# A decoder step on one core: the cached pages' TensorE work, in front of or behind the V matmuls of a turn

### What does this kernel compute?

```python
def peer(h, w_q, subkeys, u, v):            # per block of 128 tokens
        q = (xb @ w_q).reshape(PEER_BLOCK, PEER_HEADS, 2, PEER_HALF)
        s = jnp.einsum('thpc,hpnc->thpn', q, subkeys)
        ...                                 # top 16 of 128 on two sides, top 16 of their sums: e, best
        g = jax.nn.softmax(best, axis=-1).reshape(PEER_BLOCK, PEER_HEADS * PEER_TOPK)
        a = jax.nn.gelu(jnp.einsum('td,tkd->tk', xb, u[e]), approximate=False)
        return jnp.einsum('tk,tkd->td', (g * a).astype(xb.dtype), v[e])

def key_nope(lat, w_uk, g_kn_nope):         # keys of the cached rows
    return rmsnorm(jnp.einsum('...c,chd->...hd', lat, w_uk), g_kn_nope)
```

### Which lines change?

On TensorE the three pieces of page work of a turn (second key half of the page before, transposes of the page after, projection and first key half) leave `background`, which runs in front of the V matmuls (`expert_turn`), and run behind them. The programs of the other engines are as before.

```diff
@@ background(t) of TensorE @@
-                if t - 1 in page_turn:
-                    project_half(*page_turn[t - 1], 1)
-                if t + 1 in page_turn:
-                    turn_page(*page_turn[t + 1])
-                if t in page_turn:
-                    project_page(*page_turn[t])
...
+            def page_work(t):
+                if t - 1 in page_turn:
+                    project_half(*page_turn[t - 1], 1)
+                if t + 1 in page_turn:
+                    turn_page(*page_turn[t + 1])
+                if t in page_turn:
+                    project_page(*page_turn[t])
+
             for t in range(FIRST, TURNS):
                 background(t)
                 if t >= 0:
                     expert_turn(t)
+                page_work(t)
```

### What did one profiled run look like?

One profiled execution on the slowest core, in us unless ns is written; L12 is line 12 of the kernel. 1 busy time (PEld: TensorE's weight loads), 2 busy tenths in 40 slices (PEclk: granted clock), 3 DMA queues, 4 the chain that ended last, 5 costly groups with the idle time before them and its releaser, 6 DMA issues.

```text
span 3883.8 us, 39442 instructions
## 1 busy us (share of the span) xinstructions
PE 2997.2 (77%) x11275; PEld 1295.6 (33%) x11275; DVE 2328.2 (60%) x6463; ACT 1044.7 (27%) x4465; POOL 1205.0 (31%) x1061
## 2 busy tenths in 40 slices
PE   8866777598788897697897977988966575576757
PEld 1134444344334342343443423443421131112411
DVE  0144343588877677667776756677776545555464
ACT  0012122144334342143343432433421111111111
POOL 0000000143333333243333433434334444524442
PEclk9977787799899998898998998999987877768775
DMA  9910000499999899899999998999989999989996
GB/s 313 339 62 3 3 1 26 172 398 386 367 372 381 349 382 362 341 410 367 412 402 342 399 398 357 412 376 409 409 349 396 422 421 405 421 241 389 421 419 199
DMA packets 217304, 1265.23 MB, mean 326 GB/s; under 512 B 22867, under 2 KB 44132, under 8 KB 77283
## 3 DMA queue, kind: packets, MB, share of 16 engines
q0 software_dynamic: 150016, 1090.59, 70.5%
q1 hardware_dynamic: 67069, 172.12, 12.0%
HBM read 1259.28 MB, written 3.79 MB: 325 GB/s over the span
## 4 chain that ended last, share of the span: by engine, by line
PE 46%; DMA 24%; DVE 16%; issue 6%; ACT 4%; POOL 2%; SPq 1%; DVEq 0%; another core or an unknown queue 0%; POOLq 0%; ACTq 0%; PEldq 0%
PE bank L990 17%; DMA ring<-in_uv,work 14%; PE bank L730 7%; PE bank L842 5%; DMA mod_mix<-in_uv,work 4%; PE bank L581 4%; DMA big<-in_uv,work 4%; DVE ring L1685 2%; PE bank L747 2%; ACT work L1235 2%; PE bank L682 1%; PE bank L626 1%; POOL ring L1266 1%; PE bank L718 1%; PE bank L659 1%
## 5 line engine op out<-in xcount | busy, mean ns | idle before, releaser
L990 PE MATMUL bank<-ring,work 128*64 128x512 f32 (+1 forms) x2112 | 943.6, 723 | 306.7 <-ACT work L1235 303.4
L1266 POOL DMA_INDIRECT ring<-in_uv,work x528 | 600.3, 1137 | 946.0 <-PE bank L990 843.7
L1685 DVE CUSTOM_DVE_ANT_0 ring<-ring,mod_smp 128x1024 f32<-128x1024 f32 x512 | 621.6, 1223 | 292.9 <-DMA ring<-in_uv,work 292.2
L1266 POOL DMA_INDIRECT big<-in_uv,work x264 | 304.2, 1152 | 1193.1 <-DVE work L1581 751.3
L730 PE MATMUL bank<-big 128*128 128x512 f32 x1024 | 523.1, 634 | 0.0
L1235 ACT ACTIVATE work<-small,work 128x64 f32<-128x64 f32 (+1 forms) x1056 | 308.9, 339 | 758.2 <-DVE work L1696 667.8
L990 PE MATMUL bank<-big,work 128*64 128x512 f32 (+1 forms) x1056 | 336.0, 741 | 171.4 <-ACT work L1235 171.4
L990 PE MATMUL bank<-work 128*64 128x512 f32 (+1 forms) x528 | 316.3, 729 | 182.4 <-ACT work L1235 182.4
L990 PEld LDWEIGHTS bank<-ring,work 128*64 128x64 f32 (+1 forms) x2112 | 215.0, 154 | 685.0 <-ACT work L1235 415.0
L1685 DVE CUSTOM_DVE_ANT_0 big<-big,mod_smp 128x1024 f32<-128x1024 f32 x256 | 309.4, 1223 | 128.2 <-DMA big<-in_uv,work 126.3
L1222 ACT ACTIVATE work<-work 128x2 f32<-128x2 f32 (+1 forms) x528 | 106.2, 201 | 997.3 <-DVE work L1685 985.3
(11 more groups left out here) (264 smaller groups left out, 3720.3 us busy)
## 6 DMA issues: line engine op xcount, KB each, us to landing
big<-in_wk SPq DMA_DIRECT2D x48, 1152.0 KB
big<-in_w_ada SPq DMA_DIRECT2D x24, 2048.0 KB, 8.4
work<-in_cache_mla SPq DMA_DIRECT2D x104, 160.0 KB
ring<-in_uv,work POOLq DMA_INDIRECT x528
big<-in_uv,work POOLq DMA_INDIRECT x264
ring<-in_w_mla_out SPq DMA_DIRECT2D x1, 4096.0 KB, 21.1
big<-in_w_mla_out SPq DMA_DIRECT2D x4, 1024.0 KB, 11.7
mod_smp<-in_cache_mla SPq DMA_DIRECT2D x24, 160.0 KB
```

Of the source, the lines that this page charges most:

```text
L990: last = mm(out, diag[0:rows, t % 2, j, 0:min(m, HALF)], s[0:rows, D + half * 512:D + (half + 1) * 512], start=(k == 0 and (n < S0 or j == ...
L1266: pool.indirect_dma_start(slot[g % SLOTS][0:m, :], None, T["uv"].rearrange("l e d -> (l e) d"), bass.IndirectOffsetOnAxis(index[0:m, k * G ...
L1685: dve.tensor_tensor_reduce(u, u, hb[0:m, :], 1.0, 0.0, ALU.mult, ALU.add, dots[0:m, at:at + 1]).then_inc(sem("dots_set"), 1)
```

### How long did it take before?

| | |
|---|---|
| time, median of 3 (range) | 3881.28 us (3880.86 to 3881.95) |
| the profiled execution: its time, its span | 3885.64 us, 3883.8 us |
| busy over the span: TensorE, VectorE, ScalarE, GpSimd | 77%, 60%, 27%, 31% |
| mean granted TensorE clock | 0.858 |
| page stage, 1200 to 1500 us: TensorE, VectorE, ScalarE busy | 257.6, 229.9, 120.2 us of 300 |
| the same: granted clock, DMA share, GB/s | 0.95, 0.94, 375 |
| chain that ended last: TensorE, DMA, VectorE, issue, ScalarE | 46%, 24%, 16%, 6%, 4% |

### What happened to the run time?

New time over old: 1.1613, so slower.

| | before | after |
|---|---|---|
| time, median (range) | 3881.61 us (3880.86 to 3883.4) | 4504.8 us (4501.32 to 4520.47) |
| ratio, 95% interval | | 1.1613 (1.1585 to 1.164) |
| span of the profiled execution | 3883.8 us | 4500.9 us |

The kernel is 623 us slower. The instruction counts are the same (39442). The keys (L730), the projection (L718, L720) and the transposes (L708, L709) keep theirs. First the shares by engine, from the page of the kernel after, and the windows: busy us (x instructions) of TensorE, its weight load, VectorE, ScalarE and GpSimd, then granted clock, DMA share, GB/s.

A forecast was written before the change was run, and what follows sets the result against it. Bound: a serial ring through TensorE, ScalarE and VectorE. Turns of 7.9 and 8.1 us become 8.4 with uncovered work, 9.1 with the lower clock; 256 x (9.1 - 5.96) = 800 us more gives 4680 us, 8 in 10 between 4460 and 4880.

The forecast's parts named there:

- all turns of the page stage slow down and nothing else: Page stage: 256 changed turns, two for each of 128 pages, go from 5.96 to 9.1 us, 800 us in all.
- The ring's sum at full clock: TensorE, ScalarE and VectorE in series, diagonals through V and page work to weights: 7.9 us with projection, about 8.1 otherwise.
- the squares: ScalarE, between page copy and gelu: four squares at 0.449 us each, 1.8 us of the ring.
- The page copy: ScalarE, in the other turn of a page: 0.64 us added to the ring.
- second half and transposes: TensorE, in the other turn of a page: a shorter piece of page work, 2.5 us against 2.85.
- the handovers: Between the steps of the ring: 0.35 us in its sum.
- The additions: On top of the ring: 0.4 us for query projections, table loads and uncovered copies, then 0.6 to 0.9 for the clock.
- The clock: TensorE, idle over 3 us each turn: granted clock about 0.85, stretching its 4.6 us of ring work by 0.6 to 0.9.
- The rival: V first frees slots some 2.6 us earlier, gathers start earlier, ScalarE's wait is hidden: about 3840 us; chance of faster 0.03.

### Why was the prediction right, and which terms were off?

The main cause of the 623 us is a ring between TensorE and ScalarE. (V stands for the matmuls that add the v rows; page work is the projection and key products of a cached page, its transposes, and ScalarE's copy and squares of them.) In its list of work ScalarE squares the page's keys behind the diagonals of a turn and in front of the gelu of the next. With the page work in front of V, these squares ran beside V. Behind V, ScalarE waits for V and page work before it can start them, and TensorE waits for the diagonals that come out of the next gelu. ScalarE's waits for page work in the page stage grew from 290 to 1385 us. What shows the cause is the run that left TensorE's new order alone and moved ScalarE's page copy and squares behind the next diagonals: it took 3919 us where the changed kernel takes 4505 and the kernel before 3884, and ScalarE's waits for page work fell back to 274 us.

Point by point:

- That all turns of the page stage slow down and nothing else: right. The 256 page turns went from 1472 to 2095 us; the others changed by under 8 us. The prediction set them at 5.96 us before, but that is the mean of the stage with its other turns; page turns alone took 5.75 us. The rise is 2.43 us a turn, against the 3.1 us forecast.
- The ring's sum at full clock: the path was named step by step and was the right one, but it was set at 7.9 us for a projection turn, where the trace shows 6.98, and at 8.1 us for the other (its own terms add to 8.2), where the trace shows 6.85 (1607.26 to 1614.11). The main mis-sized term is the squares. The prediction added the mean of the operation (262 ns) and of the read of its accumulator (187 ns), four times: 1.8 us. In the timeline they start every 0.27 to 0.28 us, since the read overlaps the operations beside it, and from the first square to the gelu pass 1.12 us (1605.86 to 1606.98). The page copy likewise: 0.38 and 0.26 us, but the second starts 0.28 us after the first and the squares 0.16 us later (1612.31, 1612.59, 1612.75), 0.44 in place of 0.64. The rest is smaller: second half and transposes take 2.28 us to the copy's start (1610.03 to 1612.31), not 2.5, and the handovers less than the 0.35 us set for them.
- The additions: the prediction gave 0.4 us for query projections, table loads and copies that get no cover, and 0.6 to 0.9 us for the clock, 1.0 to 1.3 together. Measured, mean less full-clock ring is 8.18 - 6.92 = 1.27 us, so this sum held. By the estimate of the clock's part below (0.5 us) its split did not: the clock took less and the rest more, some 0.8 us, which no run measured apart. The difference between 4680 and 4505 us is then the ring, 256 x (8.0 - 6.92) = 277 us too much, less 256 x 0.21 = 54 us for the turns of before set too long and 256 x (1.27 - 1.1) = 43 us for the additions. So the errors partly offset each other, which is luck, and the measured time lies only 45 us inside the lower end of the range.
- The clock: forecast 0.85, measured 0.88 over the page stage. Its part is secondary. The V and key matmuls in the page stage are about 60 ns longer than before (660 to 721, 634 to 693); with four pairs of V matmuls and four key matmuls a turn that is about 0.5 us, an estimate of 125 us over 256 turns. TensorE's whole busy time in the stage, for the same work, rose by 163 us (1733 to 1896). Filling TensorE's wait with matmuls gave 46 us back while the clock rose by 0.02 alone. With only the second key half and the transposes behind V the kernel lost 214 us at a stage clock of 0.92, against 0.93 before: there the loss came almost without the clock. With only the projection behind V it lost 218 us, hardly more, at a stage clock of 0.88. What no run reached is a clock of 0.93 with the ring closed in both turns of a page, so the exact part stays open, above 46 us and by these estimates near 125.
- The rival, that V in front frees its slots earlier, so that the gathers start earlier and the kernel gets faster (3840 us): the gathers did stop being the limit (DMA share 0.96 to 0.78), but because turns became longer, not because data came earlier. VectorE's wait for the gathers into the largest group of slots fell from 292 to 179 us over the run, and bought nothing, since the ring has no DMA in it. With V in front and the ring opened on ScalarE the kernel took 3919 us, so the order alone gave no gain there either.

The two halves of the change do not have separate prices. With only the projection behind V the kernel took 4102 us (218 us over), with only the second half and the transposes 4098 us (214 us over), and with both 4505 us. Where one turn of a pair is open, it shrinks to a median of 4.14 us and repays part of the long one.

The Trainium skill (Perfetto Trace Analysis, Optimization Strategy) advises finding the gaps of the engine in question, and which semaphore and which instruction end them. Here that has to be done once more from the other side: TensorE's gaps end with ScalarE's diagonals, and ScalarE's with TensorE's key products, and only the two together show the ring.

### What carries over to other kernels?

When work moves behind another piece on one engine, look at who consumes it and what that consumer does next: if its next output feeds the piece that was put in front, the move turns two overlapping stages into one serial ring, although no instruction and no wait was added. Such a move needs a shift by one turn on the consumer too. Here the shift brought back 588 of the 623 us, and the 12 turns where it was left out account for the 35 us that stayed. Size a ring from starts in the timeline, not from the sum of mean durations.

### What did the runs show of the hardware?

The prediction let the idle time of the ring lower TensorE's clock in every turn. In the trace most of the short waits left it at full speed, and it fell behind longer ones. The kernel after: first three windows, then TensorE's timeline, around a turn with two table loads on ScalarE.

```profile
1600.00:1628.00 28.00, 24.54 (x98) 13.00 (x98) 17.93 (x57) 6.94 (x40) 6.83 (x8) 1.00 0.78 289
1629.00:1645.00 16.00, 9.59 (x26) 4.57 (x26) 3.21 (x7) 6.92 (x26) 1.88 (x2) 0.67 0.65 250
1632.70:1641.30 8.60, 8.55 (x19) 3.72 (x20) 0.00 (x0) 0.00 (x0) 1.88 (x2) 0.51 0.44 156
```

```profile
1601.12 1.94 PE L984 MATMUL bank<-big,work 128*64 128x512 f32 x8 [2.73 <-ACT work L1238]
...
1632.74 3.68 PE L984 MATMUL bank<-big,work 128*64 128x512 f32 x8 [4.81 <-ACT work L1238]
...
1637.83 3.62 PE L730 MATMUL bank<-big 128*128 128x512 f32 x4
```

The first window holds among others two waits, of 2.73 and 2.27 us, at a clock of 1.00. After the wait of 2.73 us the V matmuls took 1.94 us at the full 2.4 GHz; after 4.81 us they took 3.68 us, at 1.2 GHz (granted clock 0.51 from 1632.7 to 1641.3 us), and the key matmuls behind them 3.62 instead of 1.98 us. That round took 14.4 us. Over the page stage of this kernel, the V matmuls of 88 turns came behind a TensorE idle of 2.0 to 2.5 us, and in 66 of them they took under 2.05 us; of the 39 turns with an idle over 4 us none did, and in 33 they took over 3.3 us. The Trainium skill (TensorE: Matmul & The Clock Gate, HAM oscillation) describes bursts that start cold after waits between them; the trace agrees for the long wait, with 3.68 against 1.94 us.

The long wait holds one table load, of 1.28 us (1630.23 in the chain below), with a copy in front of it (0.48 us) and the softmax's exponentials behind it (0.69 us): together some 2.5 us more than in a plain round. The load back to gelu (1642.71) lies in the next wait, in the same round of 14.4 us.

```profile
1630.23 1.28 ACT L1172
1631.51 0.01 issue
1631.53 0.02 ACT work L1172
...
1642.71 1.28 ACT L1225
1644.00 0.01 issue
1644.01 0.21 ACT work L1225
```

The Trainium skill (ScalarE: Activation LUTs, What ACT_TABLE_LOAD costs) gives 1283 ns for the load and about 1380 ns more for a drain. The trace has 1283 ns for the load; it starts 0.02 us after the end of the operation before it, and the next operation starts 0.01 us after its end (12 ns before rounding). The drain does not show here, so the measured cost of a switch is 1.3 us.
